# Nine row buffers in place of eleven in the expert stage, with the query tiles of heads 2 and 3 in buffers of their own

### What is the reference?

```
def peer_ffn(xn, wq, subkeys, u_tab, v_tab):      # 256 tokens, d = 1024, 8 heads
    q = (xn @ wq).reshape(b, s, PEER_HEADS, 2, PEER_HALF)
    sc = jnp.einsum('bshjc,hjkc->bshjk', q, subkeys)
    top_s, top_i = lax.top_k(sc, PEER_TOPK)       # 16 of 128 in each half
    ...                                           # 16 best of the 16 x 16 sums
    idx = i1 * PEER_N_KEYS + i2
    g = jax.nn.softmax(best, axis=-1)
    def chunk(args):                              # 128 tokens at a time
        ic, gc, xc = args
        act = gelu(jnp.einsum('ckd,cd->ck', u_tab[ic], xc))
        return jnp.einsum('ck,ckd->cd', gc * act, v_tab[ic])
```

### Which lines change?

The ring of row buffers has nine buffers in place of eleven. The two outer buffers hold the weights of four query tiles and are never gathered into, and the wait of units 9 and 10 for these tiles is gone.

```diff
-NBUF = 11
+NBUF = 9
...
-    rows_e = [r(ROW) for _ in range((XN_AT - r.at) // ROW)] + mem_["rows"]
+    rows_e = [r(ROW) for _ in range((XN_AT - r.at) // ROW)]
     assert len(rows_e) == NBUF
...
-    ahead_at = {m: (NBUF - 2 + i // 2, i % 2) for i, m in enumerate(WQ_AHEAD)}
+    ahead_at = {m: (i // 2, i % 2) for i, m in enumerate(WQ_AHEAD)}
 
     def query_weights(m):
 
         if m in ahead_at:
             buffer, half = ahead_at[m]
-            return rows_e[buffer][:, half * D:(half + 1) * D]
+            return mem_["rows"][buffer][:, half * D:(half + 1) * D]
         return wring[:, query_at(m) % WSLOTS, 0:D]
...
-                    if v in (NBUF - 2, NBUF - 1):
-                        pool.wait_ge(s("ahead_used"), 2 * (v - NBUF + 3))
                     if v >= NBUF:
                         pool.wait_ge(s("down_done"), v - NBUF + 1)
                     nc.gpsimd.indirect_dma_start(rows_e[v % NBUF], None, d_e, ...)
```

### Where does the old version spend its time?

One profiled execution on the slowest core, in us unless ns is written; L12 is line 12 of the kernel. 1 busy time (PEld: TensorE's weight loads), 2 busy tenths in 40 slices (PEclk: granted clock), 3 DMA queues, 4 the chain that ended last, 5 costly groups with the idle time before them and its releaser, 6 DMA issues. The chain is left out here.

```text
span 2174.6 us, 22790 instructions
## 1 busy us (share of the span) xinstructions
PE 1819.3 (84%) x7412; PEld 1150.1 (53%) x7412; DVE 1348.8 (62%) x3105; ACT 845.3 (39%) x2337; POOL 672.3 (31%) x584
## 2 busy tenths in 40 slices
PE   7979887788887788798889787797787778899897
PEld 6958543343333232587764343343232238799797
DVE  6668847657657645584776647757656457466632
ACT  4361343343344333335134333333334347265230
POOL 4000444454454342220025444454444300000420
PEclk9999999999999999898989999999999999899998
DMA  6427999999999999542779999999999954353001
GB/s 238 142 80 290 368 421 421 421 421 421 421 421 418 421 422 419 190 137 86 271 281 411 421 421 421 421 421 422 421 421 422 421 227 146 107 175 118 1 1 49
DMA packets 107687, 660.93 MB, mean 304 GB/s; under 512 B 11952, under 2 KB 13360, under 8 KB 41648
## 3 DMA queue, kind: packets, MB, share of 16 engines
q0 software_dynamic: 73728, 536.90, 59.5%
q1 hardware_dynamic: 33840, 122.56, 15.8%
HBM read 658.37 MB, written 1.05 MB: 303 GB/s over the span
## 5 line engine op out<-in xcount | busy, mean ns | idle before, releaser
L624 PE MATMUL banks<-big 128*128 128x512 f32 x1680 | 810.4, 625 | 207.5 <-ACT big L852 206.7
L1183 DVE SCALAR_TENSOR_TENSOR big<-big 128x1024 bf16<-128x1024 f32 x420 | 509.6, 1225 | 400.7 <-DMA big<-in_experts,big 399.9
L928 POOL DMA_INDIRECT big<-in_experts,big x420 | 471.7, 1123 | 878.9 <-PE banks L624 539.3
L624 PEld LDWEIGHTS banks<-big 128*128 128x128 f32 x1680 | 314.2, 197 | 686.3 <-ACT big L852 367.7
L844 ACT ACTIVATE big<-big 128x1 f32<-128x1 f32 x512 | 102.0, 199 | 555.1 <-DVE big L1183 549.4
L852 ACT ACTIVATE big<-constants,big 128x128 f32<-128x128 f32 x512 | 205.6, 402 | 60.5 <-PE banks L624 14.9
L624 PE MATMUL banks<-expert_rows,big 128*128 128x512 f32 x368 | 174.8, 609 | 28.9 <-ACT big L852 28.8
L1183 DVE SCALAR_TENSOR_TENSOR big<-expert_rows,big 128x1024 bf16<-128x1024 f32 x92 | 112.0, 1225 | 80.1 <-DMA expert_rows<-in_experts,big 80.0
L848 ACT ACTIVATE big<-big 128x1 f32<-128x1 f32 x512 | 150.8, 294 | 17.6
L928 POOL DMA_INDIRECT expert_rows<-in_experts,big x92 | 108.9, 1183 | 124.4 <-PE banks L624 85.6
L1505 PE MATMUL banks<-x_parts,chunk_parts 128*128 128x256 f32 x1056 | 134.6, 287 | 4.7 <-DVE chunk_parts L1495 4.7
(11 more groups left out here) (364 smaller groups left out, 2154.6 us busy)
## 6 DMA issues: line engine op xcount, KB each, us to landing
big<-in_ada SPq DMA_DIRECT2D x48, 512.0 KB, 7.7
weight_ring<-in_w_in SPq DMA_DIRECT2D x40, 512.0 KB, 4.5
weight_ring<-in_gdn_in SPq DMA_DIRECT2D x32, 512.0 KB, 3.4
weight_ring<-in_wq SPq DMA_DIRECT2D x24, 512.0 KB, 7.8
weight_ring<-in_w_out SPq DMA_DIRECT2D x16, 640.0 KB, 4.3
weight_ring<-in_lru_in SPq DMA_DIRECT2D x16, 512.0 KB, 4.2
big<-in_experts,big POOLq DMA_INDIRECT x420, 20.8
expert_rows<-in_wq SPq DMA_DIRECT2D x8, 512.0 KB, 6.5
```

The lines of the kernel that those rows point to most:

```text
L624: last = nc.tensor.matmul(sums_e[tt][:, c * 512:(c + 1) * 512], diag[:, v % NDIAG], rows_e[v % NBUF][:, D + c * 512:D + (c + 1) * 512], st ...
L928: nc.gpsimd.indirect_dma_start(rows_e[v % NBUF], None, d_e, bass.IndirectOffsetOnAxis(ap=expert[:, h, tt, a:a + 1], axis=0)).then_inc(arri ...
L1183: nc.vector.scalar_tensor_tensor(waste[:, v % 2], rows_e[v % NBUF][:, 0:D], 1.0, x_rows[:, tt], ALU.mult, ALU.mult, accum_out=dots[:, v:v ...
```

### What were the times without the change?

| what | value |
|---|---|
| time, median of 3 runs | 2169.64 us (2169.16 to 2175.45) |
| the profiled execution's own time | 2176.74 us |
| its span | 2174.6 us |
| PE, DVE, ACT, POOL busy | 84%, 62%, 39%, 31% of the span |
| gathers (the software DMA queue) | 73,728 packets, 536.90 MB |
| all other tensor loads (the hardware DMA queue) | 33,840 packets, 122.56 MB |
| VectorE idle before the dots of L1183, until a gather landed | 399.9 us and 80.0 us (two groups of tiles) |
| GpSimd idle before the gathers of L928, until TensorE freed a buffer | 539.3 us and 85.6 us (two groups of tiles) |

### What did the forecast say?

The expert stage was taken as bound by its DMA transfers at 420 GB/s. A loss of 3.2 us in a layer, 6.5 us with both, plus about one for dry bursts, gave 2177 us, between 2169 and 2188 in 8 of 10 cases.

### What happened to the run time?

The kernel needs nearly the same time, 0.4% more.

The kernel became slower: 2181.07 us (median of 13 runs, 2176.4 to 2187.1) against 2172.07 us for the kernel before (13 runs, 2169.16 to 2176.16), a ratio of 1.004 with a 95% interval of 1.003 to 1.005. That is 9.0 us. The profiled execution took 2181.02 us, its span is 2178.9 us.

What follows compares the result with a forecast made beforehand.

Steps and rivals of the forecast that it cites:

- The steady part: Mid expert stage: two buffers fewer cut the quickest landing from 13.7 to 8.7 us, above 5.6; the rate stays.
- The start: Start of each layer's expert stage: fewer gathers issued ahead of TensorE's first multiplication; 3.2 us lost per layer, never regained.
- The growth of the hole: Start of each layer's expert stage: transfer hole grows from 2.8 to 6.0 us, 3.2 us lost in a layer.
- one step of 1.7 us ahead of: Start of the stage: unit 9 waits for a multiplication 1.7 us before unit 11's 251.35, so comes at 249.6.
- Both holes: First layer's start: engines empty 248.6 to 251.35 us before (2.8 us), 243.6 to 249.6 after (6.0 us).
- The one microsecond added for bursts that run dry: Steady part: about 1 us more for VectorE's bursts of choosing that do run the gather queue dry.
- The removed wait for the query tiles: Start of the stage: the wait that goes away ended at 242.74 us and held up nothing.
- The way to no change: Start of the stage: weight and modulation loads fill the hole, time stays 2170 us; chance 0.42 for within 0.3%.

### Why was the prediction right, and where its sum was short?

Forecast were 2177 us (2169 to 2188) and a chance of 0.52 for slower; measured were 2181.07 us against 2172.07 before. The main cause is the hole in the transfers at the start of each layer's expert stage: nine gathers in place of eleven are issued before TensorE's first multiplication frees a buffer, and the DMA engines, which bound the stage, run out of work for about two units' time more (they moved 66 GB/s from 247 to 252 us, against 419 before). With eleven gathers ahead at the start and nine buffers afterwards, the kernel took 2173.36 us, as before (2172.33); with nine ahead and eleven buffers afterwards it took 2181.98, as after the change (2181.07). These two kernels separate the two halves of the change, and the loss goes with the start.

- The steady part was forecast to lose nothing, because the quickest landing there would fall from 13.7 us to about 8.7 and stay over what a gather needs at the least. It fell to 8.7, and the rate stayed at 421 GB/s. Right. With eleven gathers ahead and seven buffers afterwards the shortest landing was 5.4 us and the kernel took 2207.42 us, so nine is not far from the edge.
- The start was forecast to cost a hole in each layer, never regained. Right: VectorE's dots are late by 6.8 and 2.7 us at unit 20 of the two layers, and by 6.7 and 2.5 us at unit 255.
- The growth of the hole was put at 3.2 us a layer. This term was too small. The forecast had the first gather that waits for a multiplication, unit 9 in a ring of nine, issued "one step of 1.7 us ahead of" unit 11 in the ring of eleven. There is no such step: in a ring of n buffers unit n waits until `down_done`, the count of multiplied units, reaches n - n + 1 = 1, so unit 11 before and unit 9 after wait for the same multiplication. The trace shows it: that first waiting gather comes 30.2 and 31.7 us after unit 0 before and 31.9 and 29.9 after, the same on the mean of the layers (30.9). The hole grows by the full two units, 2 x 2.49 = 5.0 us a layer and 10.0 us in all, where 9.0 us were measured (6.5 to 10.9 by the interval). With only seven gathers ahead in the ring of eleven, four units fewer, four such terms in each of the two layers are 19.9 us, and 21.4 were measured (16.9 to 23.5).
- Both holes were counted from the issue of unit 0 at 2.49 us a unit: before the change the engines should have been empty from 248.6 to 251.35 us. They weren't: from 247 to 252 us their share was 1.01. After the change the count had them empty from 243.6 us, and from 242 to 247 us their share was still 1.02. The work lasted some 4 us longer than counted in both kernels. The error stands in both holes and drops out of their difference; the forecast didn't argue that, so it was luck.
- The one microsecond added for bursts that run dry had no ground: from unit 20 on the dots lose nothing in either layer (6.8 to 6.7 us, 2.7 to 2.5). By luck it made up for a part of the short term. The forecast also started from the median of three runs, 2169.64 us, where thirteen gave 2172.07, which is 2.4 of the 4.1 us between the forecast and the measured time.
- The removed wait for the query tiles, which held the gather of unit 10 until 242.74 us, was said to hold up nothing. The windows agree: the DMA engines were full while it lasted and after it (a share of 1.01 from 242 to 247 and from 247 to 252 us). No run leaves out that wait alone with eleven gathers ahead; with the wait kept and nine gathers ahead the kernel took 2181.98 us, against 2181.07 without it.
- The way to no change was that other loads fill the hole. They don't: the engines moved 66 GB/s between 247 and 252 us, against 419 before the change.

The first layer lost 6.7 us and the second 2.5, in place of 5.0 each, and the traces point to TensorE's granted clock, which at one place fell in a different layer in each of the two (it was not tried by itself). While the query tiles are made, TensorE waits 2.4 to 2.5 us for ScalarE, just ahead of a group of eight score matmuls (a head's queries times its sub-keys). In the kernel after, that group took 2.00 us in the first layer and 1.16 in the second; in the kernel before it took 1.16 in the first and 2.08 in the second. The group in the two layers, in the kernel before and then in the kernel after:

```profile
234.40 1.16 PE L574 MATMUL banks<-big 128*128 128x128 f32 x8 [2.47 <-ACT big L811]
...
1121.49 2.08 PE L574 MATMUL banks<-big 128*128 128x128 f32 x8 [2.40 <-ACT big L811]
```

```profile
234.41 2.00 PE L574 MATMUL banks<-big 128*128 128x128 f32 x8 [2.39 <-ACT big L811]
...
1123.00 1.16 PE L574 MATMUL banks<-big 128*128 128x128 f32 x8 [2.39 <-ACT big L811]
```

The windows view of the first layer, the kernel after (length, busy us of TensorE, its weight loads, VectorE, ScalarE and GpSimd, then TensorE's clock, DMA share and GB/s):

```profile
234.00:236.00 2.00, 1.59 (x8) 1.60 (x9) 1.86 (x5) 0.35 (x2) 0.00 (x0) 0.63 1.03 434
236.00:238.00 2.00, 2.00 (x7) 1.64 (x7) 1.90 (x6) 0.84 (x2) 0.00 (x0) 0.52 1.02 426
```

The same of the kernel before:

```profile
234.00:236.00 2.00, 1.60 (x11) 1.55 (x12) 1.86 (x4) 0.75 (x4) 0.00 (x0) 1.00 1.00 422
236.00:238.00 2.00, 2.00 (x11) 1.74 (x11) 1.90 (x6) 0.43 (x2) 0.00 (x0) 1.00 1.02 430
```

0.63 and 0.52 of full speed mean that the lower level, 1.2 GHz, was granted for most of these 4 us, in place of 2.4 GHz (1.00). From the start of that group to the first multiplication of a unit it is 14.6 to 14.7 us with the slow group and 13.0 to 13.1 without, so that multiplication comes 1.5 to 1.7 us later and the hole is longer by that. Two more kernels bear it out. The trace with only seven gathers ahead has the slow group in the first layer alone and loses 12.5 and 7.6 us in the two layers, on either side of 4 x 2.49 = 10.0. The one with nine ahead and eleven buffers has it in both and loses 6.4 us in the first, where the kernel before had the fast group, and 4.8 in the second, where that was slow too.

### What carries over to other kernels?

In a ring of buffers two numbers count, and they had different prices here. In the steady part the depth was free as long as the shortest time from issue to landing stayed over the shortest that any gather took (13.7 and 8.7 us with eleven and nine buffers, against 5.4 to 5.6); at 5.4 us, with seven, it cost. So read the minimum, take one unit's time off for each buffer given up, and compare. At the start the ring holds all the work that the transfers have until the first buffer comes free, and each buffer given up cost about a unit's transfer time per start. That holds where the work runs out before the first buffer comes free, as it just did with eleven (a share of 0.89 from 252 to 257 us); with a stock that lasts longer the first buffers given up should cost less, which no run here tried. A buffer that is used once, for the first round only, was worth as much here as one that stays in the ring.

### What did the runs show of the hardware that was not expected?

The shortest time from issue to landing of a gather of 1.05 MB is 5.4 to 5.6 us in each of the six traces, and with seven buffers in the steady part the minimum stopped there; at the steady rate the transfer itself would be an estimated 2.49 us of it. The Trainium skill, SBUF — State Buffer, section "The DMA setup-cost knee", fits the time of a transfer by about 2 us and the bytes at 436 GB/s, which would make an estimate of 4.4 us for such a gather; the traces show 1.0 to 1.2 us more.

After the same wait of 2.4 to 2.5 us the group of eight score matmuls ran at full speed (1.16 us) in some starts and at the lower clock (2.00 to 2.08 us) in others: of the twelve starts in the six traces seven were slow, in the first layer, in the second or in both. Why it differs from one start to the next stays open.

A dip in the recorded rate need not cost time. Between 680 and 690 us the kernel after moved 345 GB/s at a share of 0.93 (the kernel before 402 at 1.00), yet its dots fell back against the kernel before by 0.3 us only, from 6.4 us at unit 176 to 6.7 at unit 184. The engines' records run ahead of the landings: in the last 10 us of the first layer's gathers the kernel before moved 34 GB/s, and its dots still waited for landings at their usual pace:

```profile
870.00:880.00 10.00, 7.56 (x16) 2.41 (x14) 4.69 (x8) 3.19 (x12) 0.00 (x0) 1.00 0.08 34
```

```profile
873.18 1.22 DVE L1183 SCALAR_TENSOR_TENSOR big<-big 128x1024 bf16<-128x1024 f32 x1 [2.19 <-DMA big<-in_experts,big]
...
875.65 1.23 DVE L1183 SCALAR_TENSOR_TENSOR big<-big 128x1024 bf16<-128x1024 f32 x1 [1.24 <-DMA big<-in_experts,big]
```

The last of them started at 878.11. So in this stage the losses were summed from the dots and not from the rate in the windows. What lies between the recorded packets and the landing stays open.
